# A decoder layer on eight cores: own rows on ScalarE's queue, later parameters, and TensorE transposes between two tiles

### What does this kernel compute?

```python
h = layer_norm(concat([meta, x]), ln_in_g, ln_in_b)           # what the change touches
proj = h @ w_in                                               # xr, gate_r, xp, g_logits
y_a = rglru_branch(xr, gate_r, ...) @ w_proj_a                # conv, gated recurrence, GeLU gate
y_b = pool_branch(xp, pool_w, pool_scale) @ w_proj_b
mix_out = (gates_a * y_a + gates_b * y_b) @ w_out
h = layer_norm(ALPHA * h + mix_out, ln1_g, ln1_b)
ids, wts = peer_retrieve(h, w_q, sub_keys)                    # 8 heads, 16 experts each
ffn = peer_experts(h, ids, wts, expert_u, expert_v)           # gathered rows of u and v
h = layer_norm(ALPHA * h + ffn, ln2_g, ln2_b)
```

### What does the change do?

The own rows are issued by ScalarE instead of SyncE, ahead of the identity; the parameters are issued by ScalarE only after the own rows have landed; 18 instead of 16 transposes of the identity stand before the own rows' transposes, and 14 more stand between those and the transposes of tile 1.

```diff
-WARM = (16, 8)
+WARM = (18, 8, 14)
...
-            for k in range(3):
+            for k in (1, 2):
                 rows_in(k)
             stream(STREAM[:6])
...
             pe.wait_ge(ident_in, 16)
             keep_warm(WARM[0], X_BANK[0])
             row_transposes(OWN_TILE)
+            keep_warm(WARM[2], X_BANK[0])
             row_transposes(1)
...
             ch = Steps(act, act_step)
+            own_at, own_n = TILES[OWN_TILE]
+            S_.dma_start(tile_rows(OWN_TILE), xs_d[own_at:own_at + own_n, :]).then_inc(x_in[OWN_TILE], 16)
             S_.dma_start(ident[:, :], ident_d).then_inc(ident_in, 16)
-            S_.dma_start(par[:, :], par_d).then_inc(par_in, 16)
...
             ch.done(S_.activation(lam[:, 11, 1:2], lam[:, 11, 0:1], ACT.Sqrt))
+            act.wait_ge(x_in[OWN_TILE], 16)
+            S_.dma_start(par[:, :], par_d).then_inc(par_in, 16)
             deviation(OWN_TILE)
             row_spread(SPREAD_TILE)
             act.wait_ge(par_in, 16)
```

### What did one profiled run look like?

One profiled execution on the slowest core, in us unless ns is written; L12 is line 12 of the kernel. 1 busy time (PEld: TensorE's weight loads), 2 busy tenths in 40 slices (PEclk: granted clock), 3 DMA queues, 4 the chain that ended last, 5 costly groups with the idle time before them and its releaser, 6 DMA issues.

```text
span 361.0 us, 5344 instructions; the slowest of 8 cores (357.9 to 361.0 us)
## 1 busy us (share of the span) xinstructions
PE 232.8 (64%) x1986; PEld 139.7 (39%) x1986; DVE 245.4 (68%) x615; ACT 125.0 (35%) x269; POOL 82.7 (23%) x95
## 2 busy tenths in 40 slices
PE   5589999999999999854336654075342253333653
PEld 4256899896897445440013121022010010000332
DVE  2689989567589973668896446985467964444453
ACT  1857537648869911234121100311031200000001
POOL 0000000000040500353317232145333174332500
PEclk9999999999999999986558576578555555555598
DMA  6999999994989999299999999999999999999991
GB/s 186 336 327 336 329 325 323 345 331 156 261 289 289 331 338 328 80 305 318 348 339 334 346 340 343 347 339 314 333 341 339 334 339 349 348 346 324 321 324 45
DMA packets 22491, 111.23 MB, mean 308 GB/s; under 512 B 3088, under 2 KB 3504, under 8 KB 14400
## 3 DMA queue, kind: packets, MB, share of 16 engines
q0 software_dynamic: 10928, 72.37, 59.7%
q1 hardware_dynamic: 11152, 38.33, 32.4%
q10 hardware_dynamic: 384, 0.18, 0.2%
HBM read 110.61 MB, written 0.26 MB: 307 GB/s over the span
## 4 chain that ended last, share of the span: by engine, by line
DMA 37%; PE 31%; DVE 16%; issue 7%; POOL 4%; ACT 3%; POOLq 0%; SPq 0%; DVEq 0%; ACTq 0%
DMA uv<-uv_d,idx 31%; PE ps L462 6%; PE ps L464 6%; PE ps L463 6%; PE ps L659 5%; PE ps L469 5%; DMA uv<-uv_d,last_idx 4%; POOL uv L446 3%; DMA htok<-xs_d 2%; DVE M L1247 1%; PE ps L498 1%; PE ps L596 1%; DVE X L1245 1%; DVE si L1423 1%; DVE eq L1382 1%
## 5 line engine op out<-in xcount | busy, mean ns | idle before, releaser
L659 PE MATMUL ps<-uv,diag 128*32 128x256 f32 x512 | 61.1, 565 | 107.4 <-DVE diag L1481 106.8
L1474 DVE CUSTOM_DVE_ANT_0 junk<-h1dup,uv 128x1024 f32<-128x1024 f32 x64 | 78.5, 1226 | 63.5 <-DMA uv<-uv_d,idx 59.6
L446 POOL DMA_INDIRECT uv<-uv_d,idx x62 | 68.4, 1103 | 137.4 <-PE ps L659 104.7
L659 PEld LDWEIGHTS ps<-uv,diag 128*32 128x32 f32 x512 | 12.9, 133 | 149.2 <-DVE diag L1481 146.8
L1060 ACT ACTIVATE gz<-z 128x1 f32<-128x1 f32 x64 | 12.7, 202 | 131.6 <-DVE z L1474 131.4
L462 PE MATMUL ps<-ht_hi,whi 128*128 128x256 f32 (+1 forms) x128 | 37.0, 289 | 1.3 <-DVE ht_lo L1119 1.3
L464 PE MATMUL ps<-ht_hi,wlo 128*128 128x256 f32 (+1 forms) x128 | 36.5, 285 | 0.0
L463 PE MATMUL ps<-ht_lo,whi 128*128 128x256 f32 (+1 forms) x128 | 36.3, 284 | 0.0
L417 POOL DMA_DIRECT2D wo<-wo_d x8 | 4.4, 582 | 103.5 <-PE ps L464 103.5
L462 PEld LDWEIGHTS ps<-ht_hi,whi 128*128 128x128 f32 x128 | 24.1, 188 | 4.6 <-issue 2.4
L463 PEld LDWEIGHTS ps<-ht_lo,whi 128*128 128x128 f32 x128 | 24.1, 188 | 0.0
(11 more groups left out here) (198 smaller groups left out, 403.8 us busy)
## 6 DMA issues: line engine op xcount, KB each, us to landing
ring<-wgl_d SPq DMA_DIRECT2D x16, 512.0 KB, 18.5
ring<-wq_d SPq DMA_DIRECT2D x16, 512.0 KB, 14.7
ring<-wrnn_d SPq DMA_DIRECT2D x12, 512.0 KB, 18.0
ring<-wgr_d SPq DMA_DIRECT2D x8, 512.0 KB, 15.5
ring<-wpa_d SPq DMA_DIRECT2D x8, 512.0 KB, 8.0
wo<-wo_d POOLq DMA_DIRECT2D x8, 512.0 KB, 11.4
ring<-wxp_d SPq DMA_DIRECT2D x4, 512.0 KB, 15.6
ring<-wpb_d SPq DMA_DIRECT2D x4, 512.0 KB, 15.0
```

Source lines behind the costliest of these rows:

```text
L446: G.indirect_dma_start(uv[j % BUFS][:, :], None, uv_d, bass.IndirectOffsetOnAxis(ap=idx[:, j:j + 1], axis=0))\
L659: last = mm(ps[g * BATCH:(g + 1) * BATCH, bank, 0:GC], stationary, moving[:, g * GC:(g + 1) * GC], start=start, stop=stop)
L1474: V.tensor_tensor_reduce(junk[:, :], h1dup[:, j // BATCH_SLOTS, :], uv[j % BUFS][:, 0:D], 1.0, 0.0, ALU.mult, ALU.add, z[:, j:j + 1]).then ...
```

### What were the times without the change?

| | us |
|---|---|
| device time, median of 3 | 365.68 |
| profiled execution, span of the slowest core | 361.0 |
| TensorE busy, whole span | 232.8 (64%) |
| VectorE busy, whole span | 245.4 (68%) |
| TensorE busy in 40 to 90 us | 50.00 of 50.00 |
| TensorE busy in 8 to 13 us | 0.80 of 5.00 |
| share of the DMA engines busy, 8 to 30 us | 0.99 to 1.02 |
| identity, from issue to landing | 1.9 |
| own rows, from issue to landing | 3.9 |
| parameters, from issue to landing | 3.7 |

### Faster or slower?

Change in run time: +0.9%.

The changed kernel takes 369.19 us (median of 5, 368.12 to 370.20) against 365.87 us before: a ratio of 1.009, 95% interval 1.0067 to 1.0113. It is slower by 3.3 us. One of the five runs of the kernel before was a slow one (382.06 us), and the ratio leaves it out. The profiled execution's spans are 362.4 to 366.7 us over the cores, 357.9 to 361.0 before.

The account below looks back on a forecast made before the run. The prediction took the first 30 us to be bound by the chain from the first full tile's landing to the long products, with VectorE almost always busy behind the landing. Sum: 365.7 - 1.4 - 0.2 + 0.3 = 364.4 us, range 362.8 to 366.4.

Parts of the forecast that it names:

- TensorE is slow after its gap, and transposes in the gap keep it fast: Before the first full tile's transposes: fourteen identity transposes in TensorE's 4.35 us gap keep the high level, giving 0.88 + 1.39 us.
- Of the 2.3 us that TensorE gains, VectorE can take 1.4: VectorE gains only its waits before scaling the first tile, 0.63 us, and the second, 0.74 us: 1.4 us in all.
- No weights are waited for, so what is won at the front reaches the end: From 40 to 90 us TensorE is always busy and waits for no weights, so the end gains 1.4 us.
- The full tile lands 0.2 us earlier: Full tile's load: issued one issue (0.57 us) earlier but sharing the DMA engines with the own rows, put at -0.2 us.
- The late identity, own rows and parameters cost 0.3 us, as VectorE has 2.07 us of slack: Before the first full tile: later loads and fillers mostly covered by VectorE's 2.07 us of slack, charged +0.3 us.
- The rival that the prediction named for a slower kernel: Late slow fillers or late parameters hold up the first full tile by 2 us: about 367 us; slower by over 0.5%, 0.10.

### Why the change made the kernel slower

The prediction was 364.4 us (362.8 to 366.4), a small gain, with 0.10 for slower; measured were 369.19 us, 0.9% slower.

The main cause is the move of the own rows to ScalarE's queue. Alone it made the kernel slower by 1.01% (4.0 us), as much as the whole change. It acts through the order of arrival. With the own rows at the head of SyncE's queue, the first TensorE instruction had the identity at 2.96 us and the own rows' statistics began at 5.01 (means of eight cores). In the changed kernel these are 10.49 and 7.42: the identity stands behind 256 KB of own rows on its queue, while the full tiles and weights on the other queue are under way. The full tile in turn lands 2.2 us earlier (5.6 instead of 7.8 us), and that gains nothing, as VectorE scales the own rows by the parameters before it normalises the full tile. The 18 leading transposes of the identity begin at 10.49 and take 3.9 us, though the own rows are normalised at 10.3 and wait for nothing else but the identity. With only the own rows' queue moved, the added time is 4.0 us; with the leading transposes left out of that kernel, it is 1.6: the leading transposes, harmless where they filled an idle start, are over half of the loss of the move.

Point by point:

- "TensorE is slow after its gap, and transposes in the gap keep it fast": right in its effect in the changed kernel, where the full tile's eight transposes take 1.09 us instead of 1.97 and the eight gate matmuls behind them 1.94 instead of 3.33. "Keep" is not what happened on every core: on the slowest core TensorE was slow before the gap too, in the kernel before as in the changed one (eight own transposes in 1.11 us, 0.71 on other cores), and it became fast in the gap's transposes. Nor does it always work: with TensorE's transposes alone changed, the gap's fourteen were themselves slow on four of eight cores (2.80 to 3.25 us instead of 1.75).
- "Of the 2.3 us that TensorE gains, VectorE can take 1.4": right in the changed kernel. From the normalising of the full tile to the first long product it is 9.02 us instead of 10.39 (means), 1.37 less.
- "No weights are waited for, so what is won at the front reaches the end": wrong for a kernel that starts on time. With TensorE's transposes alone changed, the time was 362.32 us against 362.72, a ratio of 0.9998, mostly because TensorE then waited 2.8 us per core for gate weights (0.6 before). The busy share of 40 to 90 us, on which this step rested, says nothing of 13 to 28 us. In the changed kernel TensorE waits for no gate weights, since everything was already 5.8 us late there; that the step held in it is luck.
- "The full tile lands 0.2 us earlier": it lands 2.2 us earlier (means), and it is not on the path any more. The own rows are.
- "The late identity, own rows and parameters cost 0.3 us, as VectorE has 2.07 us of slack": this is the step that failed. The term is 5.8 us in the trace (the full tile normalised at 16.73 instead of 10.91). The own rows' scaling by the parameters starts 6.6 us later (15.52 instead of 8.96), and the slack covers 0.7 of it: the 2.07 us were those of the slowest core alone, the mean of the eight is 0.7, and three cores had none. The leading transposes were put at 5.5 us and start at 10.5; the own transposes were put at 10 and end at 15.2; the parameters were put at 10 and land at about 15.4, 8.1 us after their issue at 7.3. Each landing was taken from the trace of a queue that had the identity at its head, and given only little more for the load. The rival that the prediction named for a slower kernel was just this, late fillers or late parameters in front of the first full tile; it was put at 2 us and came out near three times as large.
- The parameters' wait matters less than it seems. With only the parameters issued late, the kernel takes 2.0 us more (364.70 against 362.72, ratio 1.0045). In the changed kernel VectorE goes on 0.3 us after the own transposes on average, 1.2 at most, and with the parameters issued at once again the ratio is 1.0082 instead of 1.009. Delays that run side by side don't add: 1.01% for the queue and 0.45% for the parameters alone, 0.9% for both together with the gap's transposes, which give something back.

The sum from the runs: +5.8 us to the normalising of the full tile, -1.4 on TensorE and VectorE behind it, +4.4 at the first long product, +4.2 at the first gather, +3.3 in the time. The last 0.9 us isn't explained. The profiled executions don't settle it: their longest spans differ by 5.7 us, as on average of the cores the stretch from the first gather to the end takes 213.5 us in the changed kernel and 211.7 before, while in the six kernels with parts or variants of the change, on one other chip, it takes 210.7 to 212.0.

The reverse order on ScalarE's queue doesn't mend it: with the identity first, the parameters second, the own rows third and no wait, the identity comes at 6.0 us, the own rows at about 11.4, and the time is 1.43% over before; 0.8 us of the delay are the gap's transposes, slow there and over only when the full tile is long ready. Why the identity is late there too, at the head of its queue and issued at the same time, isn't settled. Two things differ from before: SyncE's queue starts with a full tile, and the own rows stand behind the small loads on ScalarE's. The Trainium skill, page "DMA: Bandwidth & Descriptors", section "Queues, rings and completion order", says that each DMA engine goes round between the queues that have work for it, a packet at a time; the traces agree in kind, as the small loads of one queue slow down once the other has a backlog (with only the parameters issued late, 8.0 us instead of 4.1 on a ScalarE queue that has nothing else to do), but no run here shows the packets' order.

### What carries over to other kernels?

A second queue, though still empty, is not a second road: the own rows at its head took 6.6 us to land where they had taken 4.1 at the head of the queue that the full tiles use, and the small loads behind or beside a backlog took two to five times as long as in the trace of before. Look at what lands later when a load is moved, and not only at what lands earlier. A slack that an engine shows on one core need not be there on the others, and work that stands first in an engine's program holds up what is ready behind it. Filler work that waits for a load is free only while that load comes first; when a change delays the load, move or drop the filler. Before a gain at the front is carried to the end, look at the waits just behind it for the stream that would be next to be late.

### What did the runs show of the hardware?

- A load of 45.5 KB, behind one of 64 KB on its queue, landed 3.7 us after its issue when issued at 1.2 us; with nothing else under way on its queue it took 8.1 us when issued at 5.6 us (core 2 of the kernel with only the parameters late; 8.0 the mean of the cores, whose DMA engines were 93 to 101% busy from 5 to 13 us). 64 KB took 1.9 us at the head of the queue before the change (mean 2.2), 5.9 us at the head of the same queue when the other began with a full tile (mean 5.2), and 9.5 us behind 256 KB of its own queue (mean 9.1). The Trainium skill, page "DMA: Bandwidth & Descriptors", section "Issuing engines are not separate DMA queues", has its title as the lesson.
- TensorE's level can fall from 2.4 to 1.2 GHz in a short idle time. In the kernel before, on four of the eight cores, the eight own transposes took 0.71 us; after 2.2 to 2.9 us of idling the full tile's eight took 1.97 us instead of 1.09, and the granted clock reads 0.50 (1.2 GHz) from 9 or 10 us to between 15 and 17 us. The idle time alone doesn't tell when it falls: with only the own rows' queue moved, two cores idled for 2.2 us, still took 1.09 us for the transposes, and their granted clock fell to 0.50 only as these ended; the eight gate matmuls behind took 3.6 us instead of 1.94.
- The granted clock doesn't show the slow level before the first rise. On the other four cores of the kernel before it reads 1.00 throughout the first 28 us, while the durations are the slow ones from the start (eight own transposes 1.11 us, the full tile's 1.97). There the level is to be read from the durations.
